# The first chunk products and three masks of the next pair of heads are issued ahead of the recursion over states; modulation products and sums change places

## Chip, core and metric

One Trainium2 chip, one core. The metric is device microseconds (us) of one execution. Lower is better. All matrices are float32. The large products are made as three passes over pairs of rounded parts ("hi" and "lo"), the small ones directly in float32.

## The reference, cut to what matters

The program is a transformer-like block on 256 tokens (with 256 context tokens), width 2048. Two of its parts are touched by the change.

The first is a bidirectional RWKV-7 mixer of 16 heads of 64 channels. Its core is a recursion over tokens, in both directions:

```python
def wkv7_scan(r, w, k, v, kk, a, s0, reverse, emit):
    def step(S, inp):
        r_t, w_t, k_t, v_t, kk_t, a_t = inp
        sa = jnp.einsum('bhvk,bhk->bhv', S, -kk_t)
        S = (S * w_t[:, :, None, :] + sa[..., None] * (kk_t * a_t)[:, :, None, :]
             + v_t[..., None] * k_t[:, :, None, :])
        y = jnp.einsum('bhvk,bhk->bhv', S, r_t) if emit else None
        return S, y
```

The second is a gated network with a convolution over three tokens, width 5632:

```python
def conv_ffn(h, P):
    u = depthwise_conv(h @ P['ffn_w_gate'], P['ffn_conv_w'], P['ffn_conv_b'])
    return (jax.nn.gelu(u, approximate=True) * (h @ P['ffn_w_val'])) @ P['ffn_w_down']
```

Beside both run products that belong elsewhere: the modulation `silu(c) @ w_ada + b_ada`, which yields shifts, scales and gates. In this kernel a part of it is made on TensorE and a part as row sums on VectorE.

## The kernel before

Five engines run instruction lists written out by hand, and each waits on counting semaphores. Every step that another engine waits for has a label ("al0", "GH1", "Z16") in a list per engine; `done(instruction, label)` adds one to the engine's semaphore, and `act_at`, `dve_at`, `pe_at` wait until the other engine has passed a label. The lists fix the order, so a step that is moved in one engine's code is moved in its list as well.

**The loop over pairs of heads** (`for it in range(8)`) makes the RWKV core, two heads at a time, 512 tokens in eight chunks of 64, two directions d = 0 and 1. One passage is called a pair. Its stages on TensorE (PE), with the work of VectorE (DVE) and ScalarE (ACT) between them:

- `from_keys(d)` and `chunk_pairs(done, d)` ("al0", "al1") multiply scaled keys of each chunk with each other. "al1" is made at the start of a pair; "al0" was already made in the pair before, since it belongs to the next pair's first work. DVE turns "al" into the start of a triangular inverse in five masked steps, `inverse_step(then, d, 0..4)`; the last is called "I0" or "I1".
- Five levels of the inverse, `level_b` and `level_xy` ("B", "X", "Y"). Beside them are the products of the next pair's keys ("kn", "w0", "a0", "kx"), the row products "bon" and "g".
- `solve(d)` ("WU0", "WU1"), then `chunk_steps(d)` ("GH0", "GH1"), each giving a transition and an input per chunk, and `chunk_outputs` ("Q").
- The recursion over states: six steps i = 1..6 for both directions. PE multiplies the state with the chunk's transition (label "Z" with d and i, 2 matmuls), DVE scales and adds (`state(d, i)`, tile `zs`). PE's step i + 1 waits for DVE's step i.
- "YZ" multiplies the states with the queries (tile `qt`).

Modulation products fill PE between these stages: `ada(j, kh)` is one of 24 pieces of a pair (three groups j of eight). Each reads a 512 KB buffer, of which there are three (`ada_raw`); GpSimd (POOL) reloads a buffer after PE has used it. After the eighth piece of a group ACT copies the sum (`ada_take`), PE makes four small products of it (`ada_final`), and DVE adds the bias (`ada_bias`).

On DVE `scaled(done, d, act_at)` makes the scaled keys `a_s`, `b_s`, `k_s` of direction d of the next pair in four steps, and `solved(d)` copies a half of "WU" ("W0", "W1").

**The gated network** runs ten times over a loop of 48 weight chunks: 16 of the gate product, 16 of the down product of the step before, 16 of the value product. Each chunk needs a rounded copy by ACT (`whi`) and the rest by DVE (`wlo`), which run three chunks ahead of PE. Between them DVE makes row sums of the second modulation (`reduced`, tile `junk_l`), in number n = 5 or 6 to a stretch of 16 chunks, spread by `lo_ffn` over four groups of four chunks. After the value product DVE multiplies gate and value (`gated`: tile `ge`, then `ulo`), and only then goes on with `wlo` of the following chunks.

Of the kernel before, what the change touches and what calls it, by code (L numbers as in the profile page):

```python
# [20 lines left out]
ALU = mybir.AluOpType  # L21
# [3 lines left out]
P = 128  # L25
# [26 lines left out]
ADA_HEAD = 8  # L52
# [148 lines left out]
def build(nc, A, out):  # L201
    ctx = ExitStack()
    with ctx:
# [252 lines left out]

        FIRST_PE = ["kn", "w0", "w1", "a0", "a1", "kx", "al0"]
# [7 lines left out]
        RW_PE += ["WU0", "WU1", "GH0", "Q", "GH1", "Z01", "Z11", "al0"] + scan_steps("YZ")[2:]  # L465
# [4 lines left out]
        RW_DVE += ["B05", "kk", "B15", "bv", "bt", "abk0", "W0", "W1", "abk1", "GH0", "Q", "GH1"] + scan_steps("I0", "rs")  # L470
# [349 lines left out]
        def _(pe):  # L820
# [267 lines left out]
            for it in range(8):  # L1088
                dve_at = lambda n: pe.wait_ge(rw_dve, at(RW_DVE, n, it, len(FIRST_DVE)))
                act_at = lambda n: pe.wait_ge(rw_act, at(RW_ACT, n, it, len(FIRST_ACT)))  # L1090
                step = [0]
# [110 lines left out]
                def chunk_outputs(d):  # L1202

                    for b in range(2):
                        for h, e in TILES4:
                            mm = pe.matmul(PS[e][HS[h], ch(2 * d + b)], wu[d][HS[e], h, 2 + b, 0:64], arx[d][HS[e], h, b, :], start=True, stop=True)
                    for b in range(2):
                        for h, e in TILES4:
                            pe.matmul(PS[2 + e][HS[h], ch(b)], v_tok[HS[e], 2 + b, HS[h]], arx[d][HS[e], h, 2 + b, :], start=(d == 0 and b == 0), stop=False, skip_group_check=True)
                        for h, e in TILES4:  # L1210
                            mm = pe.matmul(PS[2 + e][HS[h], ch(b)], wu[d][HS[e], h, 2 + b, 64:P], arx[d][HS[e], h, b, :], start=False, stop=False, skip_group_check=True)
                    return mm
# [80 lines left out]
                ada_final(it * 3 + ADA_HEAD + 1, 0)  # L1293
# [3 lines left out]
                ada(2, 0)  # L1297
# [8 lines left out]
                solve(0)  # L1306
                ada(2, 1)
                solve(1)
                ada(2, 2)
                dve_at("W0")  # L1310
                act_at("WU0")
                chunk_steps(0)
# [9 lines left out]
                for i in range(1, 7):  # L1322
                    for d in range(2):
                        dve_at(f"GH{d}" if i == 1 else f"Z{d}{i - 1}")
                        for h in range(2):
                            mm = pe.matmul(PS[(7, 5)[d]][HS[h], ch(i % 2)], g1t[d][HS[h], SCAN[d][i], :], state(d, i)[HS[h], :], start=True, stop=True)
                        done(mm, f"Z{d}{i}")
                    if i == 1:
                        chunk_pairs(done, 0)
                    if i in (1, 3):  # L1330
                        ada(2, 5 + (i + 1) // 2)
                    if i == 6:
                        ada_final(it * 3 + ADA_HEAD + 2, 1)
# [6 lines left out]
                done(mm, "YZ")  # L1340

# [863 lines left out]
        def _(dve):  # L2205
# [377 lines left out]
            for it in range(8):  # L2583
# [41 lines left out]
                def chunk_queries():  # L2625

                    pe_at("Q")
                    for d in range(2):
                        t = TT(bec(qt[d]), eb(0, d * P, P), bec(r_s[d]), ALU.add)
                        if d == 0:  # L2630
                            own.then(t)
# [37 lines left out]
                done(TT(bv[:, :], PS[6][:, 0:TOK], v_t[:, TOK:T2], ALU.mult), "bv")  # L2669
                ada(1)  # L2670
                bonus_keys(done)
                scaled(done, 0, act_at)
                solved(0)
                solved(1)
                scaled(done, 1, act_at)
                chunk_steps(0)
                chunk_queries()
                chunk_steps(1)
                for i in range(1, 7):
                    for d in range(2):  # L2680
                        state(d, i)
                    if i == 1:
                        pe_at("al0")
                    else:
                        inverse_step(own.then if i < 6 else lambda ins: done(ins, "I0"), 0, i - 2)
# [132 lines left out]
            def lo_ffn(c, lc0, n):  # L2818

                for i in range(4):  # L2820
                    lo(c, range(lc0 + 4 * i + LA, lc0 + 4 * i + 4 + LA))
                    for _ in range((i + 1) * n // 4 - i * n // 4):
# [283 lines left out]
```

## Time and profile before

| | |
|---|---|
| median of 3 runs | 4041.01 us (4039.68 to 4045.81) |
| profiled execution, its own time | 4042.38 us |
| its span, first to last instruction | 4040.7 us |
| busy PE / DVE / ACT / POOL | 3837.3 / 2498.4 / 1731.9 / 272.9 us |
| mean granted clock of TensorE | 0.976 of full |
| the eight pairs | 730.8 to 1358.0 us |
| the ten steps of the gated network | about 1905 to 2570 us |

The profiled execution is 1.4 us longer than the median, and 1.7 us longer than its own span. Busy PE is the time in which a matmul is in the array. Matmuls overlap, so consecutive ones start closer together than their durations. The granted clock is given per stretch, as a share of 2.4 GHz; its two levels are 1.0 and 0.5.

### The profile page before, as it was taken

To read this page: it belongs to the slowest core of one execution; us is meant where nothing else is said; L and a number is where in the kernel's file an instruction comes from. 1 tells how busy PE (TensorE), PEld (TensorE's weight loads), DVE (VectorE), ACT (ScalarE), POOL (GpSimd) and SP (SyncE) were. 2 spreads that over 40 slices of the span, in tenths; PEclk is the share of its full clock that TensorE was granted. 3 is DMA by queue.
4 is the path that set the end of the run, shared out by engine and by line. 5 is a ranking of instruction groups with operands and counts; after the bars stand their busy time and mean duration, and the time that the engine had idled before them with its cause. 6 is when DMAs were issued, how large, how long until landed. Compare 5 with 4: busy or idle time off the path is not lost.

```text
span 4040.7 us, 86831 instructions
## 1 busy us (share of the span) xinstructions
PE 3837.3 (95%) x36296; PEld 3259.2 (81%) x36296; DVE 2498.4 (62%) x4413; ACT 1731.9 (43%) x3152; POOL 272.9 (7%) x437
## 2 busy tenths in 40 slices
PE   6999999899889999989999999999999999899999
PEld 3788888566666899989999999878677778787879
DVE  2544587656555686777888777754553553646365
ACT  2544333334334445455444444443343442534354
POOL 0000011232222100000000000000000000000000
PEclk7999999899999999999999999999999999999999
DMA  9422566465555686556666666532223232433335
GB/s 365 150 79 66 195 230 202 150 179 179 179 170 174 203 284 231 196 186 192 224 215 219 219 214 218 176 120 85 73 69 93 63 120 96 134 114 95 117 98 188
DMA packets 289442, 662.45 MB, mean 164 GB/s; under 512 B 21088, under 2 KB 31328, under 8 KB 287536
## 3 DMA queue, kind: packets, MB, share of 16 engines
q1 hardware_dynamic: 233392, 441.74, 33.8%
q0 software_dynamic: 55680, 215.34, 16.8%
q8 instruction: 286, 4.69, 0.5%
q14 instruction: 84, 0.69, 0.1%
HBM read 639.17 MB, written 17.83 MB: 163 GB/s over the span
## 4 chain that ended last, share of the span: by engine, by line
PE 82%; DVE 9%; ACT 3%; issue 3%; DMA 2%; SPq 0%; POOL 0%; DVEq 0%; ACTq 0%; POOLq 0%
PE psum L861 63%; PE psum L826 2%; PE psum L1123 2%; DVE wlo L2212 1%; PE psum L1173 1%; PE psum L886 1%; ACT whi L1577 1%; PE psum L841 1%; DMA ada_head<-in_w_ada 1%; PE psum L1478 1%; DVE smx L2969 1%; PE psum L1188 1%; PE psum L1054 1%; PE psum L964 1%; PE psum L948 1%
## 5 line engine op out<-in xcount | busy, mean ns | idle before, releaser
L2212 DVE TENSOR_TENSOR wlo<-raw,whi 128x512 fp32r<-128x512 f32 (+3 forms) x1568 | 1049.3, 681 | 993.6 <-ACT whi L1577 984.5
L1577 ACT ACTIVATE whi<-raw 128x512 fp32r<-128x512 f32 (+3 forms) x1568 | 969.7, 623 | 1467.9 <-PE psum L861 1442.4
L861 PE MATMUL psum<-hhi,whi 128*128 128x512 f32 (+1 forms) x2416 | 831.3, 344 | 35.2 <-DVE hlo L2252 16.9
L861 PE MATMUL psum<-hlo,whi 128*128 128x512 f32 (+1 forms) x2416 | 811.9, 336 | 0.0
L861 PE MATMUL psum<-hhi,wlo 128*128 128x512 f32 (+1 forms) x2416 | 811.9, 336 | 0.0
L861 PEld LDWEIGHTS psum<-hhi,whi 128*128 128x128 f32 x2416 | 461.7, 191 | 129.7 <-issue 54.4
L861 PEld LDWEIGHTS psum<-hlo,whi 128*128 128x128 f32 x2416 | 462.1, 191 | 46.6 <-issue 2.2
L861 PEld LDWEIGHTS psum<-hhi,wlo 128*128 128x128 f32 x2416 | 461.4, 191 | 47.5
L861 PE MATMUL psum<-fhi,whi 128*128 128x256 f32 x1408 | 401.5, 285 | 19.8 <-DVE wlo L2212 15.3
L861 PE MATMUL psum<-flo,whi 128*128 128x256 f32 x1408 | 400.2, 284 | 0.0
L861 PE MATMUL psum<-fhi,wlo 128*128 128x256 f32 x1408 | 400.0, 284 | 0.0
L861 PEld LDWEIGHTS psum<-fhi,whi 128*128 128x128 f32 x1408 | 272.1, 193 | 22.2 <-DVE wlo L2212 17.3
L861 PEld LDWEIGHTS psum<-flo,whi 128*128 128x128 f32 x1408 | 272.2, 193 | 0.0
L861 PEld LDWEIGHTS psum<-fhi,wlo 128*128 128x128 f32 x1408 | 272.1, 193 | 0.0
L861 PE MATMUL psum<-uhi,whi 128*128 128x256 f32 x704 | 201.2, 286 | 5.2 <-DVE ulo L2795 5.2
L861 PE MATMUL psum<-ulo,whi 128*128 128x256 f32 x704 | 199.9, 284 | 0.0
L861 PE MATMUL psum<-uhi,wlo 128*128 128x256 f32 x704 | 199.8, 284 | 0.0
L861 PE MATMUL psum<-mixhi,whi 128*128 128x512 f32 (+1 forms) x512 | 173.6, 339 | 5.6 <-ACT stmp L2172 3.9
L861 PE MATMUL psum<-mixhi,wlo 128*128 128x512 f32 (+1 forms) x512 | 172.1, 336 | 0.0
L861 PE MATMUL psum<-mixlo,whi 128*128 128x512 f32 (+1 forms) x512 | 172.1, 336 | 0.0
L679 POOL DMA_DIRECT2D ada_raw<-in_w_ada x192 | 136.5, 711 | 383.4 <-PE psum L826 359.7
L670 POOL DMA_DIRECT2D red_raw<-in_w_adaT x128 | 67.8, 530 | 1172.5 <-DVE mod L2223 1170.3
(433 smaller groups left out, 7030.3 us busy)
## 6 DMA issues: line engine op xcount, KB each, us to landing
raw<-in_w_in SPq DMA_DIRECT2D x328, 512.0 KB, 3.8
ada_raw<-in_w_ada POOLq DMA_DIRECT2D x192, 512.0 KB, 4.5
red_raw<-in_w_adaT POOLq DMA_DIRECT2D x128, 512.0 KB, 4.5
raw<-in_w_out SPq DMA_DIRECT2D x96, 512.0 KB, 3.7
raw<-in_w_gate SPq DMA_DIRECT2D x88, 512.0 KB, 4.4
raw<-in_w_val SPq DMA_DIRECT2D x88, 512.0 KB, 4.2
raw<-in_w_down SPq DMA_DIRECT2D x88, 512.0 KB, 4.3
ada_head<-in_w_ada SPq DMA_DIRECT2D x64, 512.0 KB, 10.4
```

Source lines behind the costliest of these rows:

```text
L670: pool.dma_start(red_raw[m % 2][:, :], A["w_adaT"][m // 2 * P:m // 2 * P + P, m % 2 * HALF:m % 2 * HALF + HALF]).then_inc(red_in[m % 2], 16)
L679: pool.dma_start(ada_raw[c % ADA_RAW][:, :, :], A[w][256 * kh:256 * kh + 256, bass.ds(col, N)].rearrange("(a p) n -> p a n", p=P)).then_in ...
L826: mm = pe.matmul(PS[4][t:t + 32, 0:256], sc[:, 2 * kh + kk, :], src[:, kk, nh * 256:nh * 256 + 256], start=(kh == 0), stop=(kh == 7), tile ...
L841: mm = pe.matmul(PS[4][:, 256 + 2 * m:258 + 2 * m], ada_sb[:, (m % 2) * P:(m % 2) * P + P], C("sel", 4 * cond + 2 * (m // 2), 4 * cond + 2 ...
L861: mm = pe.matmul(dst, l, r, start=(k == 0 and i == 0 and first), stop=(k == nch - 1 and i == 2), skip_group_check=True)
L886: pe.matmul(PS[bank][:, 0:src.shape[-1]], ones, src, start=(j == 0), stop=(j == of - 1)).then_inc(n_mm, 1)
L948: pe.matmul(PS[4 + u % 2][:, :], qn[a % 2][:, h, q0:q0 + P], k_sb[a % 2][:, h, :], start=True, stop=False)
L964: mm = pe.matmul(PS[7][:, 0:TOK], v_sb[a % 2][:, kt, h * P:h * P + P], (probT, probT2)[h][:, kt, :], start=(kt == 0), stop=(kt == 3))
L1054: done(pe.matmul(PS[5 + j % 2][:, :], lw2[0:LORA, j, :], (wl if j < 2 else al)[0:LORA, j % 2, :], start=True, stop=True), step)
L1123: return pe.matmul(PS[2 * d][HS[1 - e if l == 1 else e], ch(g)], aT[d][HS[1 - e], g, :], xinv[d][HS[1 - e], g, :], start=True, stop=True)
L1577: act.activation(whi[:, lc % HL, 0:width], raw[:, (lc // 2) % RAW, lc % 2, 0:width], ACT.Copy).then_inc(w_hi, 1)
L2212: dve.tensor_tensor(wlo[:, lc % HL, 0:width], raw[:, (lc // 2) % RAW, lc % 2, 0:width], whi[:, lc % HL, 0:width].bitcast(F32), ALU.subtrac ...
```

## The change

In the loop over pairs, on PE:

- "al0" (the next pair's chunk products of direction 0) is issued behind WU1 and a modulation piece, ahead of GH0, and no longer between the first and the second step of the recursion.
- Of the pieces of group 2 the first goes behind WU0, the second behind WU1, the third behind "al0"; the seventh and eighth stand behind the second and fourth step of the recursion.
- `ada_final` of group 1 stands behind Y15 and no longer ahead of "bon"; that of group 2 behind YZ and no longer ahead of it.
- "Q" writes to other columns of PSUM, since "al0" now holds those it used.

On DVE, the masked steps 0 and 1 stand ahead of GH0, step 2 behind it, steps 3 and 4 behind the second and third recursion step; before, all five stood behind recursion steps 2 to 6. The keys of direction 1 are made partly between W0 and W1. The bias of group 1 stands behind the three steps on `bonus`.

In the gated network the row sums are spread over the first three groups of four chunks and not over four.

```diff
-        RW_PE += ["WU0", "WU1", "GH0", "Q", "GH1", "Z01", "Z11", "al0"] + scan_steps("YZ")[2:]
+        RW_PE += ["WU0", "WU1", "al0", "GH0", "Q", "GH1"] + scan_steps("YZ")
...
-                            mm = pe.matmul(PS[e][HS[h], ch(2 * d + b)], wu[d][HS[e], h, 2 + b, 0:64], arx[d][HS[e], h, b, :], start=True, stop=True)
+                            mm = pe.matmul(PS[2 + e][HS[h], ch(4 + 2 * d + b)], wu[d][HS[e], h, 2 + b, 0:64], arx[d][HS[e], h, b, :], start=(d == 0 and b == 0), stop=True, skip_group_check=True)
...
-                ada_final(it * 3 + ADA_HEAD + 1, 0)
                 act_at("a1")
                 done(pe.matmul(PS[6][:, 0:TOK], bones, bonus[:, :], start=True, stop=True), "bon")
                 level_xy(1, 5)
-                ada(2, 0)
+                ada_final(it * 3 + ADA_HEAD + 1, 0)
...
                 solve(0)
+                ada(2, 0)
+                solve(1)
                 ada(2, 1)
-                solve(1)
-                ada(2, 2)
                 dve_at("W0")
                 act_at("WU0")
+                chunk_pairs(done, 0)
+                ada(2, 2)
                 chunk_steps(0)
...
-                    if i == 1:
-                        chunk_pairs(done, 0)
-                    if i in (1, 3):
-                        ada(2, 5 + (i + 1) // 2)
-                    if i == 6:
-                        ada_final(it * 3 + ADA_HEAD + 2, 1)
+                    if i in (2, 4):
+                        ada(2, 5 + i // 2)
...
                 done(mm, "YZ")
+                ada_final(it * 3 + ADA_HEAD + 2, 1)
...
+                bonus_keys(done)
                 ada(1)
-                bonus_keys(done)
                 scaled(done, 0, act_at)
                 solved(0)
+                own.then(TT(b_s[1][:, :], kk[:, :], icl[1][:, :], ALU.mult))
+                act_at("E1")
+                own.then(STT(a_s[1][:, :], kk[:, :], -1.0, l_ex[1][:, :], ALU.mult, ALU.mult))
                 solved(1)
-                scaled(done, 1, act_at)
+                own.then(TT(b_s[1][:, :], b_s[1][:, :], l_in[1][:, :], ALU.mult))
+                done(TT(k_s[1][:, :], kdir[1][:, :], l_in[1][:, :], ALU.mult), "abk1")
+                pe_at("al0")
+                inverse_step(own.then, 0, 0)
+                inverse_step(own.then, 0, 1)
                 chunk_steps(0)
+                inverse_step(own.then, 0, 2)
                 chunk_queries()
                 chunk_steps(1)
...
-                    if i == 1:
-                        pe_at("al0")
-                    else:
-                        inverse_step(own.then if i < 6 else lambda ins: done(ins, "I0"), 0, i - 2)
+                    if i == 2:
+                        inverse_step(own.then, 0, 3)
+                    if i == 3:
+                        inverse_step(lambda ins: done(ins, "I0"), 0, 4)
...
-                    for _ in range((i + 1) * n // 4 - i * n // 4):
+                    for _ in range((i + 1) * n // 3 - i * n // 3 if i < 3 else 0):
```

PE's list from the last level of the inverse to the first of the chunk products, before (L826 is a modulation piece, L841 `ada_final`, L1295 "bon", L1177 "Y15", L1303 "g", L1188 `solve`, L1195 the start of `chunk_steps(0)`):

```order
L826 MATMUL psum<-ada_raw0_52,sc_59 32x256 x4
L841 MATMUL psum<-con_60,ada_sb_58 128x2 x4
L1295 MATMUL psum<-bonus_171,con_60 128x256
L1177 MATMUL psum<-yinv1_125,bm1_127 64x64 x16
L826 MATMUL psum<-ada_raw1_53,sc_59 32x256 x4
L1303 MATMUL psum<-gl_113,g2s_167 128x256 x2
L1188 MATMUL psum<-atok_r0_114,yinv0_124 64x128 x16
L826 MATMUL psum<-ada_raw2_54,sc_59 32x256 x4
L1188 MATMUL psum<-atok_r1_115,yinv1_125 64x128 x16
L826 MATMUL psum<-ada_raw0_52,sc_59 32x256 x4
L1195 MATMUL psum<-b_tok0_118,wu0_116 64x64 x4
```

The same place in the changed kernel, where the lines are L830, L845, L1298, L1181, L1306, L1192 and L1073 (`chunk_pairs`, "al0"):

```order
L830 MATMUL psum<-ada_raw0_52,sc_59 32x256 x4
L1298 MATMUL psum<-bonus_171,con_60 128x256
L1181 MATMUL psum<-yinv1_125,bm1_127 64x64 x16
L845 MATMUL psum<-con_60,ada_sb_58 128x2 x4
L1306 MATMUL psum<-gl_113,g2s_167 128x256 x2
L1192 MATMUL psum<-atok_r0_114,yinv0_124 64x128 x16
L830 MATMUL psum<-ada_raw1_53,sc_59 32x256 x4
L1192 MATMUL psum<-atok_r1_115,yinv1_125 64x128 x16
L830 MATMUL psum<-ada_raw2_54,sc_59 32x256 x4
L1073 MATMUL psum<-b_s0_144,a_s0_138 64x64 x4
```

`ada_final` moved behind Y15, one piece behind each `solve`, and "al0" ahead of the chunk steps.

DVE's list in the recursion before: from the chunk steps of direction 1 on (L2638 is `state`, L2546 to L2554 are masked steps 0 to 4):

```order
L2623 TENSOR_TENSOR hd1_131<-psum,dec1_173 128x512
L2638 SCALAR_TENSOR_TENSOR zs0_132<-psum,dec0_172,hd0_130 128x64
L2638 SCALAR_TENSOR_TENSOR zs1_133<-psum,dec1_173,hd1_131 128x64
L2638 SCALAR_TENSOR_TENSOR zs0_132<-psum,dec0_172,hd0_130 128x64
L2638 SCALAR_TENSOR_TENSOR zs1_133<-psum,dec1_173,hd1_131 128x64
L2546 TENSOR_TENSOR aT0_128<-psum,con_60 128x512
L2638 SCALAR_TENSOR_TENSOR zs0_132<-psum,dec0_172,hd0_130 128x64
L2638 SCALAR_TENSOR_TENSOR zs1_133<-psum,dec1_173,hd1_131 128x64
L2548 TENSOR_TENSOR xinv0_122<-psum,con_60 128x512
```

The same place in the changed kernel (L2640 is `state`, L2554 and L2556 are masked steps 3 and 4):

```order
L2625 TENSOR_TENSOR hd1_131<-psum,dec1_173 128x512
L2640 SCALAR_TENSOR_TENSOR zs0_132<-psum,dec0_172,hd0_130 128x64
L2640 SCALAR_TENSOR_TENSOR zs1_133<-psum,dec1_173,hd1_131 128x64
L2640 SCALAR_TENSOR_TENSOR zs0_132<-psum,dec0_172,hd0_130 128x64
L2640 SCALAR_TENSOR_TENSOR zs1_133<-psum,dec1_173,hd1_131 128x64
L2554 TENSOR_TENSOR xinv0_122<-xinv0_122,con_60 128x512
L2640 SCALAR_TENSOR_TENSOR zs0_132<-psum,dec0_172,hd0_130 128x64
L2640 SCALAR_TENSOR_TENSOR zs1_133<-psum,dec1_173,hd1_131 128x64
L2556 TENSOR_TENSOR yinv0_124<-aT0_128,con_60 128x512
```

Two masked steps are left inside the recursion where five were, and steps 4 to 6 have none behind them.

DVE's list at the end of a value product of the gated network before (L2212 `wlo`, L2223 a row sum in two instructions, L2792 `ge`, L2795 `ulo`):

```order
L2212 TENSOR_TENSOR wlo_51<-raw_49,whi_50 128x512 x4
L2223 ISA junk_l_110,mod2_63<-red_raw1_56,cond_l_109,mod2_63 128x1024
L2223 ISA mod2_63 128x1
L2223 ISA junk_l_110,mod2_63<-red_raw0_55,cond_l_109,vec_61 128x1024
L2223 ISA mod2_63 128x1
L2792 TENSOR_TENSOR ge_201<-ge_201,psum 128x256 x4
L2795 TENSOR_TENSOR ulo_203<-ge_201,uhi_202 128x256 x4
```

And in the changed kernel:

```order
L2225 ISA junk_l_110,mod2_63<-red_raw0_55,cond_l_109,vec_61 128x1024
L2225 ISA mod2_63 128x1
L2214 TENSOR_TENSOR wlo_51<-raw_49,whi_50 128x512 x4
L2802 TENSOR_TENSOR ge_201<-ge_201,psum 128x256 x4
L2805 TENSOR_TENSOR ulo_203<-ge_201,uhi_202 128x256 x4
```

The two row sums that stood between the last `wlo` and `ge` are gone from there.

## Rows read from the trace of the kernel before

**Rows 1.** Windows, eight pairs: us, busy (x) of PE, PEld, DVE, ACT, POOL, then PEclk, DMA.

```profile
730.80:1358.00 627.20, 571.15 (x15269) 413.14 (x15269) 370.20 (x658) 236.13 (x426) 172.63 (x253) 0.94 0.58 173
```

**Rows 2.** Timeline of PE, last pair: start, duration, what, [idle <-releaser].

```profile
1325.29 1.05 PE L841 MATMUL psum<-con,ada_sb 128*128 128x2 f32 x8 [0.50 <-ACT ada_sb L1581]
...
1327.89 0.64 PE L826 MATMUL psum<-ada_raw,sc 128*32 128x256 f32 x8
```

**Rows 3.** Timeline of DVE, last pair, into the recursion.

```profile
1342.14 0.69 DVE L2623 TENSOR_TENSOR hd<-psum,dec 128x512 f32<-128x512 f32 x1
...
1343.35 0.28 DVE L2638 SCALAR_TENSOR_TENSOR zs<-psum,dec,hd 128x64 f32<-128x64 f32 x1 [0.20 <-PE psum L1326]
1345.13 0.60 DVE L2638 SCALAR_TENSOR_TENSOR zs<-psum,dec,hd 128x64 f32<-128x64 f32 x2 [1.50 <-PE psum L1326]
...
1346.50 0.60 DVE L2638 SCALAR_TENSOR_TENSOR zs<-psum,dec,hd 128x64 f32<-128x64 f32 x2
```

**Rows 4.** Timeline of PE, last pair, recursion.

```profile
1342.89 0.27 PE L1326 MATMUL psum<-hd,g1t 64*64 64x64 f32 x2 [0.78 <-DVE hd L2623]
1342.90 0.29 PE L1069 MATMUL psum<-b_s,a_s 64*64 64x64 f32 x2
...
1344.09 0.64 PE L826 MATMUL psum<-ada_raw,sc 128*32 128x256 f32 x8
...
1351.51 1.98 PE L1339 MATMUL psum<-qt,zs 64*64 64x64 f32 x32
```

**Rows 5.** Windows, four stretches of the sixth pair.

```profile
1168.00:1172.00 4.00, 4.00 (x51) 2.74 (x51) 2.41 (x6) 0.60 (x1) 1.28 (x2) 0.72 0.81 248
1172.00:1176.00 4.00, 4.00 (x45) 2.87 (x46) 2.49 (x5) 2.29 (x5) 0.70 (x1) 0.85 0.63 194
...
1192.00:1196.00 4.00, 3.28 (x26) 2.76 (x28) 3.72 (x9) 0.00 (x0) 0.00 (x0) 0.71 0.58 187
1196.00:1200.00 4.00, 4.00 (x124) 4.00 (x127) 0.78 (x3) 0.58 (x3) 1.10 (x2) 0.50 0.20 71
```

**Rows 6.** Timelines, sixth pair: PE at GH1, `ada_final` and YZ.

```profile
1183.18 0.34 PE L1195 MATMUL psum<-b_tok,wu 64*64 64x64 f32 x8 [0.40 <-DVE hd L2623]
...
1194.10 1.86 PE L841 MATMUL psum<-con,ada_sb 128*128 128x2 f32 x8
1195.89 1.86 PE L1339 MATMUL psum<-qt,zs 64*64 64x64 f32 x29
```

**Rows 7.** Timeline of DVE, sixth pair: last of GH1; first masked step behind "al1".

```profile
1185.67 0.69 DVE L2623 TENSOR_TENSOR hd<-psum,dec 128x512 f32<-128x512 f32 x1
...
1201.05 0.69 DVE L2546 TENSOR_TENSOR aT<-psum,con 128x512 f32<-128x512 f32 x1 [4.20 <-PE psum L1069]
```

**Rows 8.** Source view of POOL's loads: modulation pieces, then row sums.

```profile
DMA to landing us min/median/max: 3.9/4.5/10.9
...
DMA to landing us min/median/max: 3.4/4.2/7.0
```

**Rows 9.** Waits of PE, 1905 to 2582: total us, times, longest us.

```profile
PE psum L861 <- DVE wlo L2212: 12.9, 9, 1.4
PE psum L861 <- DVE ulo L2795: 5.2, 1, 5.2
```

**Rows 10.** Timeline of DVE, end of a value product in the gated network.

```profile
2073.46 1.28 DVE L2223 CUSTOM_DVE_ANT_0 junk_l<-red_raw,cond_l,mod 128x1024 f32<-128x1024 f32 x1
...
2075.87 1.41 DVE L2792 TENSOR_TENSOR ge<-ge,psum 128x256 f32<-128x256 f32 x4
...
2078.54 1.89 DVE L2212 TENSOR_TENSOR wlo<-raw,whi 128x512 fp32r<-128x512 f32 x3
```

**Rows 11.** Timeline of PE behind that value product.

```profile
2077.44 0.28 PE L861 MATMUL psum<-flo,whi 128*128 128x256 f32 x1
2077.56 0.28 PE L861 MATMUL psum<-fhi,wlo 128*128 128x256 f32 x1
2079.28 0.39 PE L861 MATMUL psum<-fhi,whi 128*128 128x256 f32 x1 [1.44 <-DVE wlo L2212]
```

More of the change, by code:

```diff
@@ L455, in scan_steps, with scan_with @@
             return [f"Z{d}{i}" for i in range(1, 7) for d in range(2)] + list(more)
+        def scan_with(label, step):
+            z = scan_steps()
+            return z[:2 * step] + [label] + z[2 * step:]
         FIRST_PE = ["kn", "w0", "w1", "a0", "a1", "kx", "al0"]
@@ L469, in build @@
         RW_DVE = ["I1", "B01", "B11", "ar0", "B02", "B12", "ce", "ar1", "B03", "B13", "rc", "out", "L0", "B04", "B14", "L1", "kd"]
-        RW_DVE += ["B05", "kk", "B15", "bv", "bt", "abk0", "W0", "W1", "abk1", "GH0", "Q", "GH1"] + scan_steps("I0", "rs")
+        RW_DVE += ["B05", "kk", "B15", "bv", "bt", "abk0", "W0", "W1", "abk1", "GH0", "Q", "GH1"] + scan_with("I0", 3) + ["rs"]
         LAST_PE, LAST_ACT, LAST_DVE = ["mn", "vr"], ["sd"], ["ce", "out"]
@@ L1205, in chunk_outputs @@
                         for h, e in TILES4:
-                            mm = pe.matmul(PS[e][HS[h], ch(2 * d + b)], wu[d][HS[e], h, 2 + b, 0:64], arx[d][HS[e], h, b, :], start=True, stop=True)
+                            mm = pe.matmul(PS[2 + e][HS[h], ch(4 + 2 * d + b)], wu[d][HS[e], h, 2 + b, 0:64], arx[d][HS[e], h, b, :], start=(d == 0 and b == 0), stop=True, skip_group_check=True)
                     for b in range(2):
                         for h, e in TILES4:
-                            pe.matmul(PS[2 + e][HS[h], ch(b)], v_tok[HS[e], 2 + b, HS[h]], arx[d][HS[e], h, 2 + b, :], start=(d == 0 and b == 0), stop=False, skip_group_check=True)
+                            pe.matmul(PS[2 + e][HS[h], ch(b)], v_tok[HS[e], 2 + b, HS[h]], arx[d][HS[e], h, 2 + b, :], start=False, stop=False, skip_group_check=True)
                         for h, e in TILES4:
@@ L2628, in chunk_queries @@
                     for d in range(2):
-                        t = TT(bec(qt[d]), eb(0, d * P, P), bec(r_s[d]), ALU.add)
+                        t = TT(bec(qt[d]), eb(2, 256 + d * P, P), bec(r_s[d]), ALU.add)
                         if d == 0:
```

## The prediction

> **What bounds the kernel now.** I read the page first: TensorE is busy 3837.3 of 4040.7 us, so a gain has to come out of the places where PE has no work or works at the lower clock. Then the windows over the eight pairs: in 627.2 us PE is busy 571.2 and the mean granted clock is 0.94 [rows 1]. That is 56 us of idleness and some 37 us lost to the clock (0.06 of 627, or 4.7 a pair), the densest loss of any large stage. Next the timelines of PE and DVE at the end of a pair, where the change works, and last the waits of PE in the gated network [rows 9].
>
> In a pair's end two things should be seen. First, inside the recursion DVE sets the pace: the two `zs` of a step take 0.60 us, but step 3 starts 1.37 us after step 2 [rows 3], because a masked step of 0.7 us lies between them; the first masked step cannot start before "al0" and a modulation piece have passed on PE (1342.90 to 1344.09 and on, [rows 4]). Second, PE's clock falls when it has been thinly used: in the sixth pair it is 1.00 up to the recursion, 0.71 in its last stretch and 0.50 behind it, where PE is fully busy [rows 5]. So `ada_final`, YZ and the next pair's first products run at 1.2 GHz: `ada_final` takes 1.8 us there (1194.10 to 1195.89, [rows 6]) against 1.05 at full clock [rows 2].
>
> In the gated network PE waits 9 times for `wlo`, 12.9 us, and once for `ulo`, 5.2 us [rows 9]. The DVE rows show why: two row sums of 1.2 us each (2073.46 to 2075.87) stand ahead of `ge`, and the `wlo` that PE needs comes behind at 2078.54 [rows 10].
>
> **The change, part by part.** I write G for the end of DVE's last step of GH1, from which the recursion starts.
>
> *Up to G.* The work on PE is the same, but "al0" is now ahead: 1344.09 - 1342.90 = 1.2 us later [rows 4]. Out goes the 0.50 us that PE idled for ACT's copy ahead of `ada_final` [rows 2]: that product now stands behind "bon" and Y15, by which time ACT has long finished. Out goes too the wait at GH1 for DVE's GH0 step, 0.40 us in the sixth pair [rows 6] and none in the last, since PE arrives 1.2 us later there while DVE has only two masked steps more ahead of GH0's steps; I take 0.2. The moved modulation piece (0.64 us, [rows 2]) only changes place. DVE's steps ahead of G are not the limit: W0 and half the keys of direction 1 fill the time in which it waited for WU1. G is 0.5 us later (bounds: 0, if DVE was late everywhere; 1.2, if the 0.5 us of idleness comes back elsewhere).
>
> *From G to YZ.* Before: 1342.83 to 1351.51 = 8.7 us in the last pair [rows 3, 4], 1186.36 to 1195.89 = 9.5 us in the sixth, where `ada_final` ran at half clock all through [rows 6, 7]; I take 9.3 for the mean. After: Z11 ends 0.8 us behind G as now (1343.35 + 0.28 - 1342.83, [rows 3]). A step without a masked step beside it is a round trip: 0.46 us from PE's start to DVE's (1342.89 to 1343.35, [rows 3, 4]), 0.28 for `zs`, and some 0.06 back, 0.8 in all, in which the other direction's 0.32 fits. With a masked step it stays 1.37. So the ends are 1.6 for step 2, 2.97, 4.34, 5.1 and 5.9 for step 6, and YZ follows at 6.0, as `ada_final` is behind it now. The two pieces left inside lie under masked steps or take nothing. If the last steps run at the low clock the trip is longer; I add 0.3, so 6.3. Gain 3.0 us (2.4 from the last pair to 3.5).
>
> *From YZ to the first masked step behind "al1".* Before: 1195.89 to 1201.05 = 5.2 us in the sixth pair [rows 6, 7], nearly all at half clock. After there is `ada_final` too: 7.0 us if all is at half clock, about 4.0 if all is at full. The recursion is shorter, but thinner on PE ("al0" is gone from it), so the clock will still fall, only earlier, and will come back while this work is under way. I take two thirds at half clock: 5.9, a loss of 0.7.
>
> *Loads.* The pieces of group 2 come in 2.1 to 2.4 us steps. A buffer is needed again after three steps, some 6 us, and a load lands 4.5 us after its issue (median, [rows 8]), which itself needs about a microsecond after the release. That is close to no slack; I put 0.15 us.
>
> *Two pairs* (the sixth and seventh) also have a dip in the middle, at the idleness ahead of `ada_final`: 0.72 and 0.85 over two stretches of 4 us [rows 5], that is 3.4 us at half clock, 1.7 lost. The idleness goes, and I take it that the dips go.
>
> Sum for the pairs: 8 x (3.0 - 0.5 - 0.7 - 0.15) = 13.2, plus 2 x 1.7, 16.6 us.
>
> *Gated network.* The two row sums ahead of `ge` go into earlier groups. DVE can then start `ge` as PE ends, 2.2 us earlier, and `wlo` is ready before PE has used up its three chunks. PE's gap from 2077.56 + 0.12 to 2079.28 is 1.6 us [rows 11], nine times: 14.4. At the last step, where nothing lies between value and down product, 5.2 us shrinks to about 2.1 (the last of four `ge`, then four `ulo`: 0.15 + 0.35 + 1.4 + 0.1): 3.1. Behind this wait PE started at half clock; a shorter wait may keep it, 1 us. The groups that now hold two row sums need 4 x 0.63 + 2 x 1.2 = 4.9 us of DVE [rows 10] against 5.76 of PE (48 matmuls of 0.12 us, [rows 11]), and two in a row already occurred without a wait. Sum 18.5 us, bounds 4 and 20.
>
> All: 35 us. The profiled execution took 4042.4, 1.4 more than the median of its runs, so 4042.4 - 35 = 4007, and by the median 4006. I say 4006.
>
> **Rivals.**
>
> *The clock falls earlier and stays low for all of the tail.* For it: the recursion loses "al0", the only dense work in it, and the clock fell in every pair as it was. Then all behind YZ takes 7.0 instead of 5.9, the steps are slower, and the two dips stay: 8 x 1.4 + 3.4 = 14 us less, 4020. The Trainium skill, page "TensorE: Matmul & The Clock Gate", section "A second HAM failure mode: psum-queue depth-cycling", says that short idle gaps between groups of matmuls, if they are frequent, make the clock swing between half and full. By that, the trace agrees [rows 5], and the thinner recursion speaks for this rival.
>
> *The clock doesn't fall.* For it: the thin stretch is 2.5 to 3 us shorter. Then 4.0 behind YZ, 8 x 2.2 = 17 us more: 3989. Against it: the low clock was there in all eight pairs.
>
> *Modulation loads set the pace.* Were each load 0.7 us slower than the median, three pieces of a pair would come late, by 0.9 us in sum: 7 us less, 4013. The spread to 10.9 us [rows 8] speaks for it; only single waits were seen before.
>
> *The row sums wait for their own loads.* Each buffer serves two sums and is now wanted again 5.8 us after its release at the tightest (3.4 + 2 x 1.2). A load took 4.2, at most 7.0 [rows 8]. If a late one came in each stretch, PE would lose most of what it gained: 4020.
>
> *Slower than before.* One mechanism: the clock at half from "al0" on in every pair. The gain of 35 us is used up if each pair has 9 us more at half clock than now (4.4 lost x 8), that is, a low stretch from G to the next pair's second level. One fall that lasted about twice as long was in the trace. At 12 us more it would be 4055. It decides from 9 us.
>
> *The order doesn't do what it says,* because DVE is late for G: the two masked steps ahead of GH0's steps are 1.4 us; were PE to wait for them at GH1 in each pair, 8 x 1.4 = 11 less, 4017.
>
> **How the numbers follow.** Forecast 0.48, range of its own 3997 to 4014. Clock low throughout 0.14, no fall 0.10, loads 0.08, row sums late 0.06, DVE late 0.07, slower 0.03, and 0.04 for mixtures near no change. The range takes in all named times but the slower one: 3988 to 4022. A change of under 0.2% (8 us) could not be told from none here. Faster 0.94, same 0.03, slower 0.03.
>
> **What would show it.** In the profile after: from hd of GH1 to YZ about 6.3 us; steps 5 and 6 about 0.8 us apart, steps 3 and 4 1.37; no wait of PE on ACT ahead of `ada_final` of group 1; G within a microsecond of where it was, counted from the start of the pair's "bon"; low clock beginning inside the recursion and 3 to 5 us of it behind YZ; no wait of PE for `wlo` in the gated network and one of 2 us for `ulo`. It would be wrong if waits on modulation loads exceed 1 us a pair, if the low clock grows by more than 3 us a pair, or if `junk_l` waits for `red_raw`.

## The result, and the profile after

The changed kernel takes 4029.4 us, the median of nine executions (4018.8 to 4037.9); the kernel before took 4042.3 beside it (4034.5 to 4049.4). The ratio is 0.9968 (95% interval 0.9957 to 0.9980): 13 us less where I had said 36, outside my range. The profiled execution took 4023.8 us (span 4022.2) and is the second shortest of its nine, so its stages flatter the change a little.

The stages in the profiles show at once where the forecast held. I take three landmarks in both: the first product of "al0", the first and the last `ge`.

| stage | before | after | difference | forecast |
|---|---|---|---|---|
| start to first "al0" | 723.1 | 727.3 | +4.2 | 0 |
| first "al0" to first `ge` (pairs, and what lies behind) | 1139.0 | 1133.4 | -5.6 | -16.6 |
| first to last `ge` (gated network) | 711.8 | 694.2 | -17.6 | -18.5 |
| last `ge` to the end | 1466.8 | 1467.3 | +0.5 | 0 |

The first row is the same code in both. In the after profile PE was at half clock for 10.2 us between 185 and 206 us, and for 3.4 us there in the before profile; that explains a part of the 4.2. Two executions of the same code differ by this much, so a difference of 4 us in one row is noise.

The waits of PE in the gated network after (to set beside [rows 9]; columns as there):

```profile
PE psum L865 <- DVE ulo L2805: 2.7, 1, 2.7
```

The nine waits for `wlo` are gone, and that for `ulo` has shrunk from 5.2 to 2.7. On DVE, at the end of a value product, `ge` now stands directly behind the last `wlo` ([rows 10] had two row sums there):

```profile
2068.07 0.69 DVE L2214 TENSOR_TENSOR wlo<-raw,whi 128x512 fp32r<-128x512 f32 x1 [0.81 <-ACT whi L1579]
2068.68 1.40 DVE L2802 TENSOR_TENSOR ge<-ge,psum 128x256 f32<-128x256 f32 x4
```

The pairs are another matter. The window of [rows 1], now of the changed kernel, has more work in it (15404 matmuls against 15269, as the pairs move faster through it), but a lower clock, 0.93:

```profile
730.80:1358.00 627.20, 576.95 (x15404) 417.85 (x15405) 374.42 (x665) 236.06 (x427) 173.48 (x253) 0.93 0.56 174
```

The fifth pair shows every term. First PE from "bon" to the recursion and on (timeline; start, duration, what, [idle <- releaser]):

```profile
1085.29 1.05 PE L845 MATMUL psum<-con,ada_sb 128*128 128x2 f32 x8
...
1097.94 0.27 PE L1213 MATMUL psum<-arx,v_tok 64*64 64x64 f32 x1 [0.71 <-issue]
1098.78 0.64 PE L830 MATMUL psum<-ada_raw,sc 128*32 128x256 f32 x8 [0.16 <-DMA ada_raw<-in_w_ada]
1102.51 0.33 PE L1203 MATMUL psum<-v_tok,k_tok 64*64 64x64 f32 x2 [1.54 <-issue]
...
1104.41 0.33 PE L1331 MATMUL psum<-hd,g1t 64*64 64x64 f32 x4 [0.75 <-DVE hd L2625]
...
1112.87 1.86 PE L845 MATMUL psum<-con,ada_sb 128*128 128x2 f32 x8
```

`ada_final` of group 1 (1085.29) has no idle time ahead of it, as forecast ([rows 2] had 0.50). But between the solve and the recursion stand two gaps of PE with the releaser "issue", 0.71 and 1.54 us: PE waited for nothing that the profile shows. And `ada_final` of group 2, now behind YZ, runs at half clock (1.86). The DVE side of the same pair:

```profile
1103.67 0.69 DVE L2625 TENSOR_TENSOR hd<-psum,dec 128x512 f32<-128x512 f32 x1
...
1106.71 0.60 DVE L2640 SCALAR_TENSOR_TENSOR zs<-psum,dec,hd 128x64 f32<-128x64 f32 x2
...
1108.07 0.60 DVE L2640 SCALAR_TENSOR_TENSOR zs<-psum,dec,hd 128x64 f32<-128x64 f32 x2
1109.38 0.60 DVE L2640 SCALAR_TENSOR_TENSOR zs<-psum,dec,hd 128x64 f32<-128x64 f32 x2 [0.70 <-PE psum L1331]
1110.31 0.60 DVE L2640 SCALAR_TENSOR_TENSOR zs<-psum,dec,hd 128x64 f32<-128x64 f32 x2 [0.33 <-PE psum L1331]
...
1118.44 0.69 DVE L2548 TENSOR_TENSOR aT<-psum,con 128x512 f32<-128x512 f32 x1 [3.43 <-PE psum L1073]
```

G is 1104.36, YZ starts 6.6 us later, and the next pair's first masked step 7.5 us behind YZ. In the sixth pair of this trace the clock stayed up, and the steps are 0.78 to 0.79 us apart, `zs` at 1189.44 and 1190.22:

```profile
1188.65 0.60 DVE L2640 SCALAR_TENSOR_TENSOR zs<-psum,dec,hd 128x64 f32<-128x64 f32 x2
1189.44 0.60 DVE L2640 SCALAR_TENSOR_TENSOR zs<-psum,dec,hd 128x64 f32<-128x64 f32 x2 [0.18 <-PE psum L1331]
1190.22 0.60 DVE L2640 SCALAR_TENSOR_TENSOR zs<-psum,dec,hd 128x64 f32<-128x64 f32 x2 [0.18 <-PE psum L1331]
...
1195.12 0.69 DVE L2548 TENSOR_TENSOR aT<-psum,con 128x512 f32<-128x512 f32 x1 [1.82 <-PE psum L1073]
```

There the stretch behind YZ (1190.88) takes 4.2 us, not 7.5. So the same work in the same order takes 3.2 us more or less with the clock alone.

Averaged over the pairs, read off the timelines (WU is the start of `solve(0)`; "tail" runs from YZ to the first masked step behind "al1"):

| kernel | WU to G | G to YZ | tail |
|---|---|---|---|
| before | 14.3 | 10.1 | 4.9 |
| after | 17.3 | 6.5 | 6.3 |
| forecast of after | 15.9 (14.3 + 0.64 + 1.2 - 0.2) | 6.3 | 5.6 (4.9 + 0.7) |

### The profile page after: what moved, and what is told of

Same layout as the page of the kernel before. It is cut to its first block, busy times and chain, and to the rows that moved or that the text cites. A ratio compares the mean times of both kernels' runs of the same rounds, so it can differ in the third digit from the quotient of the medians.

```text
span 4022.2 us, 86839 instructions
## 1 busy us (share of the span) xinstructions
PE 3839.6 (95%) x36296; PEld 3261.4 (81%) x36296; DVE 2497.0 (62%) x4413; ACT 1733.8 (43%) x3152; POOL 274.2 (7%) x437
## 4 chain that ended last, share of the span: by engine, by line
PE 85%; DVE 7%; ACT 3%; issue 2%; DMA 2%; SPq 0%; POOL 0%; DVEq 0%; ACTq 0%; POOLq 0%
PE psum L865 65%; PE psum L830 3%; PE psum L1127 2%; PE psum L1177 1%; PE psum L890 1%; DVE wlo L2214 1%; PE psum L845 1%; DMA ada_head<-in_w_ada 1%; PE psum L1480 1%; DVE smx L2979 1%; PE psum L1192 1%; ACT whi L1579 1%; PE psum L1058 1%; PE psum L1122 1%; PE psum L968 1%
## 6 DMA issues: line engine op xcount, KB each, us to landing
ada_head<-in_w_ada SPq DMA_DIRECT2D x64, 512.0 KB, 10.1
```

## The experiments

All were timed in five rounds against the kernel before, whose medians beside them were 4041.3 to 4046.5; so ratios are compared, not medians. The clock is the mean granted clock over all executions of a kernel. For the kernel before it is 0.9762 beside e1 to e4, 0.9757 beside e5 to e8, 0.9760 beside e9 to e11 and 0.9767 beside e12. The last two columns are of the one profiled execution: the time from the first "al0" to the last YZ, and the stretches at half clock that begin within it. (Every kernel enters it in a stretch at half clock with 8 to 10 us still to run, which are not counted; only in e8 are 6.8 us of them.)

| kernel | ratio (95% interval) | clock | pairs, us | half clock begun in it, us |
|---|---|---|---|---|
| before | 1 | 0.9762 | 630.1 | 72 |
| after | 0.9968 (0.9957 to 0.9980) | 0.9743 | 623.7 | 78 |
| e1_sums_only | 0.9944 (0.9931 to 0.9956) | 0.9776 | 625.6 | 68 |
| e2_pairs_only | 1.0026 (1.0018 to 1.0035) | 0.9725 | 630.4 | 82 |
| e3_adafinal_ahead_of_yz | 0.9948 (0.9936 to 0.9960) | 0.9760 | 627.5 | 75 |
| e4_sums_and_adafinal1 | 0.9953 (0.9941 to 0.9965) | 0.9768 | 631.7 | 82 |
| e5_filled_recursion | 0.9918 (0.9905 to 0.9932) | 0.9828 | 617.4 | 20 |
| e6_pieces_in_recursion | 0.9909 (0.9894 to 0.9924) | 0.9812 | 619.7 | 41 |
| e7_filled_old_recursion | 0.9915 (0.9902 to 0.9929) | 0.9844 | 614.6 | 14 |
| e8_shifted_blocks | 0.9967 (0.9958 to 0.9977) | 0.9742 | 638.1 | 116 |
| e9_shifted_half_block | 0.9951 (0.9933 to 0.9969) | 0.9755 | 632.1 | 92 |
| e10_pieces_and_fill | 0.9924 (0.9909 to 0.9938) | 0.9817 | 634.0 | 55 |
| e11_adafinal_and_fill | 0.9916 (0.9898 to 0.9934) | 0.9830 | 611.4 | 10 |
| e12_fill_ahead_of_al0 | 0.9977 (0.9966 to 0.9988) | 0.9761 | 638.1 | 92 |

**The two halves of the change apart.** e1 is the kernel before with this line alone:

```diff
-                    for _ in range((i + 1) * n // 4 - i * n // 4):
+                    for _ in range((i + 1) * n // 3 - i * n // 3 if i < 3 else 0):
```

> The kernel before with the row sums of the gated network in the first three groups of four, and nothing else of the change. Theory A: the gated network has all of the gain that was measured and more, as its stretch in the profiled executions (first ge to last ge) went from 711.8 to 694.2 us: 17 to 18 us less than before, ratio 0.9957 (0.9950 to 0.9965), no wait of PE for wlo left. Rival B: the sums give some 6 us less over many executions (ratio 0.9985), because late loads hold the row sums in some of them, and the pairs hold the other half of the gain.

> The changed kernel with the row sums of the gated network back in all four groups: the reordering of the pairs alone. Theory A: near nothing or slightly slower, ratio 1.000 to 1.002, as each of three terms eats into the 3.5 us gained between G and YZ: PE's gaps without a wait between WU and GH1 (2.2 us a pair against 1.2 before), al0 and the piece there, and more of the tail at half clock. Rival B: 6 us or more less, ratio 0.9985 or below. My prediction on record would have 0.996.

The sums alone give 0.9944, 22 us; their gated network took 694.1 us, as in the changed kernel. The reordering of the pairs alone (e2, the changed kernel with that line undone) is not neutral but slower: 1.0026, some 11 us. Both add up to what was measured (-22 + 11 = -11, against -13), and the changed kernel against e1 says the same (0.9968 to 0.9944, 10 us). Rival B fell, and theory A had the right sign and too small a size. The clock can pay for the size: 0.9725 against 0.9762 is 0.0037 x 4040 = 15 us of full-speed time. The profile of e2 is of its second shortest execution and shows only 3 us more than before in the part from the first "al0" to the first `ge` (1142.3 against 1139.0), so the 11 us can't be divided among stages. Among e2's twelve executions the time goes with the clock too: 4042.2 us at 0.975 is the shortest, and the six over 4053.8 have 0.970 to 0.973.

**The parts of the reordering.** In e3 `ada_final` of group 2 goes back ahead of YZ:

```diff
+                ada_final(it * 3 + ADA_HEAD + 2, 1)
                 dve_at("Z16")
...
                 done(mm, "YZ")
-                ada_final(it * 3 + ADA_HEAD + 2, 1)
```

> The changed kernel with ada_final of group 2 ahead of YZ again, behind the sixth recursion step. It lay behind YZ in the change and costs 1.0 us there at full clock, 1.8 at half. Theory A: ahead of YZ it lies under DVE's last step in part (0.8 of it), so YZ comes 0.2 to 1.0 us later and all behind it 1.0 to 1.8 us less long: 0.8 us a pair, 6 us less than the changed kernel (4023). Rival C: the shorter tail only moves the low clock, and the time stays within 3 us of the changed kernel.

In time it came out as theory A had it: 0.9948 against 0.9968, 8 us less (the intervals just touch). By the medians, then, this one move is most of what the reordering loses. The lengths in the profiles show less of it: YZ is 1.2 us later after G (7.8 for 6.5), and the tail is 4.9 and not 6.3, together 0.1 us a pair. The clock is the other sign, 0.9760 for 0.9743. e4 is e1 with `ada_final` of group 1 behind Y15:

```diff
-                ada_final(it * 3 + ADA_HEAD + 1, 0)
                 act_at("a1")
...
                 level_xy(1, 5)
+                ada_final(it * 3 + ADA_HEAD + 1, 0)
                 ada(2, 0)
```

> The kernel before with the row sums moved and with ada_final of group 1 behind Y15, al0 and the masked steps where they were. Theory A: the 0.5 us that PE waits for ACT goes in each pair and the two dips of the clock in the middle of a pair too, 4 to 7 us less than with the row sums alone (ratio to before 0.994 to 0.995), which makes it faster than the changed kernel. Rival C: the idleness that goes is made up at G, where DVE is then the later one, and it equals the row sums alone (0.9957).

0.9953 against e1's 0.9944: no gain, if anything 4 us lost, so theory A fell here. The waits of PE over the pairs show why (total us, times, longest us), in e1 and then in e4:

```profile
PE psum L841 <- ACT ada_sb L1581: 4.0, 8, 0.5
PE psum L826 <- DVE mod L2229: 3.4, 8, 0.5
```

The 0.5 us for ACT is gone, but in this order the first piece of group 2 stands directly behind `ada_final`, and `ada` waits there (`mod_ready`) until DVE has added the bias: 0.4 us in each of the eight pairs. "bon" to WU is 4.8 us in most pairs, against 3.3 in e1: 1.05 for `ada_final` and 0.42 for this wait. So nothing was gained ahead of G, and e4 doesn't test the move by itself. In the changed kernel this piece stands behind WU0, and the wait does not occur. e3 and e4 have both `ada_final` at the same places and differ by that piece, "al0", the masked steps and the other pieces; their times (0.9948 and 0.9953) can't be told apart.

**Is it the clock?** In e5 PE gets work that nobody reads, in the recursion only:

```diff
                     if i in (2, 4):
                         ada(2, 5 + i // 2)
+                    else:
+                        for _ in range(2 if i == 3 else 1):
+                            pe.matmul(PS[6][:, 0:P], bones, bmean, start=True, stop=True)
```

> The changed kernel with extra products on PE that nobody reads (128x128x128 each) behind the recursion steps that have no modulation piece: one behind steps 1, 5 and 6, two behind step 3. Theory A (the pairs lose by the clock, because PE is thin in the shorter recursion): the mean granted clock rises from 0.974 to 0.978 or more, and the time falls by 8 us or more against the changed kernel (to 4020) although PE has more to do. Rival D (the low clock has another cause): the clock stays at 0.974 and the time is 0 to 8 us longer than the changed kernel's.

More work, 20 us less: 0.9918 against 0.9968, with the clock up from 0.9743 to 0.9828. The fifth pair again, windows over the stretch ahead of the recursion and the recursion (us, busy (x) of PE, PEld, DVE, ACT, POOL, then PEclk, DMA share, GB/s); first the changed kernel:

```profile
1099.60:1103.60 4.00, 2.46 (x108) 1.77 (x98) 0.67 (x2) 0.00 (x0) 0.71 (x1) 1.00 0.62 201
1103.60:1107.60 4.00, 2.55 (x40) 1.58 (x36) 3.38 (x10) 0.00 (x0) 1.43 (x2) 0.92 0.42 136
1107.60:1111.60 4.00, 3.30 (x40) 1.96 (x40) 2.75 (x9) 0.38 (x1) 0.72 (x1) 0.50 0.56 162
```

and e5:

```profile
1103.00:1107.00 4.00, 2.58 (x112) 1.83 (x104) 0.63 (x3) 0.00 (x0) 0.70 (x1) 1.00 0.84 313
1107.00:1111.00 4.00, 3.25 (x46) 2.03 (x38) 3.25 (x8) 0.00 (x0) 0.93 (x2) 1.00 0.40 123
1111.00:1115.00 4.00, 3.54 (x49) 2.21 (x50) 3.17 (x10) 0.38 (x1) 1.21 (x2) 1.00 0.61 182
```

The first window is alike in both, with PE busy 2.5 of 4 us. In the second the changed kernel has 2.55 of PE at 0.92 and e5 has 3.25 at 1.00, and from there the one runs on at 0.50 and the other at 1.00. (The 3.30 of the changed kernel's last window is work stretched by its half clock.) The steps didn't get longer by the filling: G to YZ is 6.7 us (6.5 without), and the tail 4.3 (6.3 without). The Trainium skill, page "TensorE: Matmul & The Clock Gate", section "A second HAM failure mode: psum-queue depth-cycling", tells of a kernel whose clock swings between its two levels because the engine idles briefly and often between groups of matmuls. This trace agrees: PE idle for 1.45 of 4 us between short groups, and 0.50 behind it.

The kernel before is as thin in its recursion. Its fifth pair, windows at the same distance from its G (1108.15):

```profile
1103.40:1107.40 4.00, 2.30 (x96) 1.60 (x87) 1.09 (x2) 0.00 (x0) 0.71 (x1) 1.00 0.75 239
1107.40:1111.40 4.00, 2.55 (x86) 1.78 (x84) 1.28 (x4) 0.00 (x0) 0.72 (x1) 1.00 0.44 137
1111.40:1115.40 4.00, 2.56 (x34) 1.32 (x32) 3.65 (x9) 0.38 (x1) 1.42 (x2) 0.97 0.50 141
```

So the filling shows that thin stretches cost the clock, and not that the new recursion is thinner than the old one. What did get thinner lies ahead of it: over the pairs at full clock, in the two windows from 9 to 1 us ahead of G, PE is busy 3.66 and 3.05 of 4 us before, and 2.83 and 2.75 after. Whether that stretch is what the reordered pairs lose their clock by is not shown: e12 (below) has 3.57 in the first of the two and 2.90 in the second, and its tail is still 6.7 us.

The same filling in the old recursion, on top of e1, tests whether this is a property of the new order alone:

```diff
                     if i in (1, 3):
                         ada(2, 5 + (i + 1) // 2)
+                    else:
+                        for _ in range(2):
+                            pe.matmul(PS[6][:, 0:P], bones, bmean, start=True, stop=True)
```

> The kernel before with the row sums moved, and two extra products on PE that nobody reads behind each of the recursion steps 2, 4, 5 and 6. Theory A: the low stretch of some 9 us a pair shrinks, the mean clock rises from 0.978 to 0.982 or more, and the time is 8 us or more below the 4021 of the row sums alone. Rival D: clock as before, time 0 to 10 us longer.

It isn't: 0.9915 against 0.9944, 12 us less, clock 0.9844. With the recursion filled, old order (e7) and new order (e5) are equal, 0.9915 and 0.9918. The 10 us between e1 and the changed kernel are gone when the clock is up in both, which speaks for the clock as what the reordering costs. It is no clean comparison of the orders at full clock, as e7 has three more unread products a pair and e5 the lower clock (0.9828). The control has the same five products, but ahead of "al0":

```diff
                 act_at("WU0")
+                for _ in range(5):
+                    pe.matmul(PS[7][:, 0:P], bones, bmean, start=True, stop=True)
                 chunk_pairs(done, 0)
```

> A control for e5: the changed kernel with the same five extra products a pair, but ahead of al0, where PE is fully busy anyway. Theory A (the filling works because it lies in the thin recursion): nothing is gained there, the clock stays within 0.973 to 0.976, and the products cost their own time, 5 x 0.25 to 0.35 us a pair, 10 to 14 us more than the changed kernel (ratio to before 0.9995 to 1.0003). Rival H (any additional dense work of PE in the pair lifts the clock): clock 0.978 or more and a time at or below the changed kernel's.

0.9977: 24 us more than with the same products in the recursion, so the place matters. Against the changed kernel it is 4 us more by the medians (the intervals overlap), not the 10 to 14 that I had put; the five products took 1.38 us in a row, 11 us in eight pairs. Its clock was 0.9761 (0.9767 for the kernel before beside it), against 0.9743 for the changed one. e8 and e9, which have the changed kernel's order of the pairs, had 0.9742 and 0.9755, so much of this difference is scatter. Some of the filling's effect may still be had there, and rival H is not wholly out.

The useful form of the filling is to put needed work there. e6 is e3 with one more modulation piece in the recursion and one less ahead of it (`ada(2, 3)` behind the chunk steps of direction 0 goes, and the pieces behind "Q" and GH1 become `ada(2, 3)` and `ada(2, 4)`, which is left out here):

```diff
-                    if i in (2, 4):
-                        ada(2, 5 + i // 2)
+                    if i in (2, 3, 5):
+                        ada(2, {2: 5, 3: 6, 5: 7}[i])
```

> The changed kernel with ada_final of group 2 ahead of YZ and three pieces of group 2 in the recursion (behind steps 2, 3 and 5) where two were; one less stands between WU and GH1. Theory A: G comes 0.64 us earlier, the recursion is denser, and the clock is 0.977 or more: 5 us or more below the 4022 of the kernel with only ada_final moved. Rival E (loads): the piece behind step 5 waits for its load by a microsecond or more a pair, and the time is 4022 to 4030.

0.9909, 16 us below e3, clock 0.9812: the shortest of all by its median, and no product in it is wasted. G to YZ fell to 7.1 us (e3: 7.8), WU to G to 16.6 (17.5). Two more combinations:

> e6 (three pieces in the recursion, ada_final ahead of YZ) with one extra product on PE, that nobody reads, behind each recursion step but the second. Theory A: what is left of the low clock in the pairs (41 us in e6) goes down to 15 us or less, mean clock 0.984, and the time is 5 us or more below e6's 4008: the fastest of all, 4003. Rival D: the clock rises, but the steps get longer by as much, and the time stays at 4008.

> The changed kernel with ada_final of group 2 ahead of YZ (e3) and the extra products of e5. Theory A: the two gains add, as they lie at different places: 7 us less than e5, ratio to before 0.990. Rival: ada_final ahead of YZ was worth 8 us only because all behind YZ ran at half clock; at full clock it is worth 1 to 3 us, ratio 0.9913.

e10 (e6 with one extra product behind each recursion step but the second) is not better than e6, 0.9924 with an interval that overlaps, and the clock did not rise (0.9817). In its profile, of its slowest execution, G to YZ is 8.6 us, as the steps now hold a piece and a product. Both theories missed. e11 (e3 with the filling of e5) is 0.9916 as e5 is 0.9918: its rival held. The 8 us that `ada_final` ahead of YZ had been worth in e3 are not there once the clock is up. Five kernels are 31 to 37 us below the kernel before and clear of the changed one: e5, e6, e7, e10 and e11. Which of them is best, these runs can't tell. e1, which leaves the pairs alone, is clear of the changed kernel too, if narrowly.

**The gaps called "issue".** In the changed kernel they sum to 2.2 us a pair between WU and G, before to 1.2. They stand at fixed distances. Counted from the first "al0", the first of them there comes after 1662 matmuls in both kernels, though other products stand at that place; the next 128 further on; and a pair has 1911 = 15 x 127.4. In e5 a pair has ten more, and still it has gaps at the counts of the changed kernel (5611 in the third pair, 15291 in the last). Over all of the pairs' part such gaps of more than 0.3 us sum to 25.8, 20.4 and 26.1 us in the old order (before, e1, e4) and to 28.2, 31.8 and 34.2 in the new one (after, e2, e3). They are at least as long in the fast kernels, 35.0 in e5 and 37.7 in e6, so they alone don't make the reordered pairs slow. The page gives what is loaded meanwhile (queue, kind: packets, MB, share):

```profile
q8 instruction: 286, 4.69, 0.5%
```

That is 16.4 KB a packet, and 73157 instructions of PE in the trace (36296 matmuls, as many weight loads, and 565 others) over 286 are 256 to a packet. e7 and e8, with 256 instructions more, have 287. e8 and e9 put unread small products into the idle time ahead of the pairs, to shift all that comes behind:

```diff
+            for _ in range(64):
+                pe.matmul(PS[7][0:64, 0:CH], bones[0:64, 0:CH], bmean[0:64, 0:CH], start=True, stop=True)
             pe.wait_ge(rw_dve, at(FIRST_DVE, "abk0"))
             chunk_pairs(first_done, 0)
```

> The changed kernel with 64 small products that nobody reads in the 8 us in which PE waits ahead of the pairs: they cost nothing and shift all later instructions of PE by 128 with their weight loads. Theory F (PE's gaps without a wait are those of its instruction supply, in blocks): all such gaps in the pairs now stand 64 matmuls further ahead in the program (counted from the first al0, at 327 or 455, 1598, 1726 and so on, 127.4 apart as now), and those between WU and GH1 fall elsewhere; the time moves by up to 10 us either way. Rival G (the gaps come from what the instructions wait for): they stay at 1662, 1790, 5611 and so on, and the time stays.

> As e8, but half as many products ahead of the pairs (32 calls, 64 matmuls in the records with 64 weight loads): the 64 calls of e8 were 128 matmuls, one whole block, and left the gaps where they were. Theory F (instruction supply in blocks of 127.4 matmuls): the gaps now stand half a block further ahead, counted from the first al0 at 327 or 455, 1598 or 1726, 5547, 9368 or 9496. Rival G (they belong to the code that stands there): still at 519, 1662, 1790, 5611, 9560. The time by both within 8 us of the changed kernel.

I had miscounted in e8: a float32 call is two matmuls in the records, so 64 calls shift by one whole block and can't tell the theories apart; time and gaps stayed (0.9967). e9, with 32 calls, does. Windows from the first "al0" to a gap, first e8, whose count stands behind PE's busy time:

```profile
723.70:790.64 66.94, 60.72 (x1662) 44.25 (x1663) 43.14 (x70) 28.39 (x49) 18.30 (x27) 0.92 0.51 158
```

and e9:

```profile
724.50:791.34 66.84, 61.89 (x1726) 45.38 (x1726) 45.29 (x73) 28.45 (x49) 19.02 (x28) 0.93 0.56 168
724.50:870.23 145.73, 134.08 (x3764) 97.14 (x3765) 92.33 (x157) 57.79 (x102) 41.56 (x61) 0.96 0.57 174
```

The gaps stand at 1726 and 3764: 1726 is 1662 + 64, and 3764 is 3573 + 191, where 3573 is a gap of the changed kernel and 191 is half a block and a whole one. So they are the supply of instructions, in blocks of 256, and not what the products wait for. The largest of the changed kernel is in the last pair, in the stretch on which G waits:

```profile
1333.51 0.28 PE L1213 MATMUL psum<-arx,v_tok 64*64 64x64 f32 x3 [0.81 <-issue]
1339.17 0.38 PE L1201 MATMUL psum<-wu,b_tok 64*64 64x64 f32 x3 [2.87 <-issue]
```

From the one to the other, which is one block, are 5.7 us, and 2.9 of them are the gap: the 128 matmuls, all but eight of them small, were used up in 2.8 us, and PE stood until more came. Half a block's shift made no difference in time that can be told (0.9951, interval up to 0.9969).

## Why the prediction was wrong, step by step

- **Gated network: right.** Forecast 18.5, the profile has 17.6, and the sums alone 22 us in time (17 to 28 by the interval). No wait for `wlo`, one of 2.7 for `ulo`.
- **ACT's wait and the place of `ada_final` 1: right**, 0.5 us gone, and no new wait in this order; WU comes 3.7 us behind the pair's start of "bon" in seven of eight pairs. What this alone brings at the end no run shows, since e4 has a new wait in its place.
- **G to YZ: right in length,** 6.5 us for 6.3, steps 0.8 and 1.37 apart. The length before was 10.1 and not 9.3, so the gain was 3.5.
- **Up to G: the first term that was mis-sized.** I had +0.5 with a bound of 1.2; measured +1.5: WU to G is 3.1 longer, and 1.05 of `ada_final` and 0.5 of idle time are gone ahead of "bon". "al0" and the piece cost about what their rows said: 17.3 - 2.2 - 0.6 against 14.3 - 1.2 - 0.2, the gaps and half of the time at half clock taken off, is 1.6, as forecast (1.2 + 0.64 - 0.2). But the gaps of instruction supply grew by 1.0 a pair here, and in three pairs 3 us at half clock fell into this stretch, where it had been one before. I had taken the stretch as PE-bound with a fixed length, while its dense small products outrun their instructions; before, part of that loss lay in the recursion, where PE had time. My sign "G within a microsecond, counted from `bon`" did not even fit my own terms, as `ada_final` now lies behind the start of "bon": 21.1 us for 18.0.
- **Loads: right.** Single waits of 0.27 and 0.16 us in the fifth pair, 0.7 us in all pairs. In the gated network the row sums never waited for theirs.
- **The clock behind YZ: the step that failed.** "I take two thirds at half clock: 5.9, a loss of 0.7." The profile has a loss of 1.35, and three more executions of the same order (e2, e8, e9) have tails of 6.9, 7.4 and 6.7, losses of 2.0, 2.4 and 1.8. By e3, taking `ada_final` out of the recursion's end and into this stretch cost 8 us, where I had booked the move as part of a gain. In the sum I also let the clock depend on that stretch only, and gave back 3.4 us for two dips. They left their place and others came, behind 1021.7, 1178.7 and 1339.1, between WU and G.
- **The rival "the clock falls earlier and stays low for all of the tail"** came nearest (chance 0.14): its tail of 7.0 us is about what three executions show. That the clock falls earlier is not shown: between G and YZ it was at half for 3.4 us a pair before and 3.0 after. Its 4020 was still too good, as it kept the 3.0 us of the recursion as a clean gain. e2 shows that the whole reordering loses 11 us.
- **The forecast of the order as a whole** failed because I costed moves by the time they take at the place they leave and the place they go to. e5 against e12 shows that the same five products change the time by 24 us with their place, and e2's clock can pay for all that the reordering lost.

What stays open: how much of the 11 us the gaps of supply take by their own length (some 8 us more over the pairs' part, by the profiles above) and how much by helping the clock to fall; e9 moved the gaps, but didn't remove them. Open too is which part of the reordering costs the clock.

## What to carry to other kernels

When work is moved out of a stretch in which an engine is thinly used, price first what the clock does there: find the windows in which PE is busy less than it was, see how long it ran at half clock behind them in the kernel before, and reckon with that clock for the work that follows. Look in front of the thin stretch as well as in it. Test it with products that nobody reads; if they make the kernel faster, put needed work there (e6). A profile is one execution, and where the clock falls varies: read a stage in several executions before taking its difference as a gain.

## What was not expected of the hardware

- Unread products in the recursion made the kernel faster: 20 us with five a pair in the new order (e5 against the changed kernel), 12 us with eight a pair in the old one (e7 against e1).
- PE's instructions arrive in packets of 16.4 KB, 256 instructions; a stretch that used up 128 mostly small matmuls with their weight loads in 2.8 us was left dry for 2.9 us, at a place fixed by the count of instructions.
